# The squared feed-forwards' up projections: chunks 4 and 5 with both products of a high part side by side in two banks

## The edit

Chunks 4 and 5 of both squared feed-forwards' up projections go through `dense_beside` too, so that they take two banks each and are folded on DVE, and Relu takes them from `tb`. The bank counter is set on behind the down projection by an expression instead of by 4.

```
-                turn[0] += 4
+                turn[0] += (1 - turn[0]) % 8
...
             opened("up0", "n1", (6, 0, 5, 1), lambda: token_sums(1))
-            dense("up0", 6, first=4)
-            dense_beside("up0", 16, first=6)
+            dense_beside("up0", 16, first=4)
             down("down0", 32, HT["up0"], 2)
...
             opened("up1", "n3", (6, 0, 5, 1), lambda: token_sums(3))
-            dense("up1", 6, first=4)
-            dense_beside("up1", 16, first=6)
+            dense_beside("up1", 16, first=4)
             down("down1", 32, HT["up1"], 2)
...
                         o = bank[made[(name, i)][0]]
-                        if opened and i < 6:
+                        if opened and i < 4:
                             full(act, (name, i))
...
                 for i in range(17):
-                    if 6 <= i < 16:
+                    if 4 <= i < 16:
                         fold(name, i)
```

## The computation

```
for layer in range(DEPTH):
    ...
    hn = rms_norm(h, norm_mlp_g[layer])
    h = h + jnp.square(jax.nn.relu(hn @ mlp_w1[layer])) @ mlp_w2[layer]
return rms_norm(h, final_norm_g)
```

## The kernel as it stood

| | |
|---|---|
| time, three runs | 1210.66, 1211.06, 1213.13 us; median 1211.06 us |
| the profiled execution | 1211.06 us, its span 1209.3 us |
| PE busy, of the span | 97% |
| POOL / ACT / DVE busy | 78% / 56% / 49% |
| up 0, chunks 4 and 5 | from 145.28 us of the span |
| up 1, chunks 4 and 5 | from 425.41 us of the span |

### Profiler output for the unedited kernel

How to read it: one execution, slowest core, us unless ns; L and a number is a source line. 1 busy time by engine, 2 the same in 40 slices (tenths; PEclk the granted TensorE clock), 3 DMA queues, 4 the chain that set the end, 5 groups by cost and what they waited for, 6 DMA issues and landing times.

```text
span 1209.3 us, 19396 instructions
## 1 busy us (share of the span) xinstructions
PE 1175.0 (97%) x7328; PEld 1029.9 (85%) x7328; DVE 598.1 (49%) x1142; ACT 678.4 (56%) x944; POOL 939.1 (78%) x746
## 2 busy tenths in 40 slices
PE   6999999999989999999999999999999999999997
PEld 6888988888968998888898888888887988888885
DVE  4754354211585244221372746777405575777602
ACT  5664555353665554435446556676536665767631
POOL 6856879889933879988888545999897974999894
PEclk9999999999999999999999999999999999999999
DMA  8743545545531445554655233565564642565551
GB/s 313 225 158 124 172 143 209 193 155 187 196 105 59 152 147 211 199 174 175 217 175 174 105 140 131 200 232 205 174 209 140 220 164 72 208 219 198 203 180 35
DMA packets 33273, 208.50 MB, mean 172 GB/s; under 512 B 3448, under 2 KB 7672, under 8 KB 8744
## 3 DMA queue, kind: packets, MB, share of 16 engines
q1 hardware_dynamic: 29728, 198.17, 46.7%
q10 hardware_dynamic: 3464, 9.19, 2.3%
HBM read 206.29 MB, written 1.59 MB: 172 GB/s over the span
## 4 chain that ended last, share of the span: by engine, by line
POOL 56%; issue 21%; PE 21%; DVE 1%; POOLq 0%; DVEq 0%; ACT 0%
POOL w_lo L2741 56%; PE bank L401 6%; PE bank L297 3%; PE bank L299 3%; PE bank L298 3%; PE bank L403 3%; PE bank L358 0%; PE bank L1150 0%; PE bank L361 0%; DVE arena L2643 0%; PE bank L1180 0%; POOLq L2738 0%; PE bank L1230 0%; PE bank L1250 0%; PE bank L466 0%
## 5 line engine op out<-in xcount | busy, mean ns | idle before, releaser
L2741 POOL TENSOR_TENSOR w_lo<-raw,w_hi 128x512 fp32r<-128x512 f32 x740 | 936.4, 1305 | 252.2 <-ACT w_hi L1278 252.0
L1278 ACT ACTIVATE w_hi<-raw 128x2048 fp32r<-128x2048 f32 x185 | 352.3, 1911 | 159.8 <-DMA raw<-stream 72.0
L401 PE MATMUL bank<-xs,w_hi 128*128 128x512 f32 x960 | 339.4, 399 | 0.0
L403 PE MATMUL bank<-xs,w_lo 128*128 128x256 f32 x960 | 269.6, 281 | 0.0
L401 PEld LDWEIGHTS bank<-xs,w_hi 128*128 128x128 f32 x960 | 180.4, 188 | 44.8
L403 PEld LDWEIGHTS bank<-xs,w_lo 128*128 128x128 f32 x960 | 181.4, 189 | 0.0
L586 PE MATMUL bank<-hT,w_hi 128*128 128x512 f32 x512 | 181.0, 399 | 0.0
L297 PE MATMUL bank<-xs,w_hi 128*128 128x256 f32 x576 | 165.6, 288 | 3.5 <-POOL w_lo L2741 1.2
L298 PE MATMUL bank<-xs,w_hi 128*128 128x256 f32 x576 | 162.9, 283 | 0.0
L299 PE MATMUL bank<-xs,w_lo 128*128 128x256 f32 x576 | 162.9, 283 | 0.0
L588 PE MATMUL bank<-hT,w_lo 128*128 128x256 f32 x512 | 143.8, 281 | 0.0
(11 more groups left out here) (345 smaller groups left out, 1687.4 us busy)
## 6 DMA issues: line engine op xcount, KB each, us to landing
raw<-stream SPq DMA_DIRECT2D x185, 1024.0 KB, 4.9
arena<-ln_rows ACTq DMA_DIRECT2D x5, 1024.0 KB, 5.0
arena<-vec_scratch ACTq DMA_DIRECT2D x8, 256.0 KB, 6.3
con<-consts SPq DMA_DIRECT2D x1, 1288.0 KB
h<-x SPq DMA_DIRECT2D x2, 512.0 KB, 7.7
out<-h SPq DMA_DIRECT2D x4, 256.0 KB, 2.4
con<-pool_mat ACTq DMA_DIRECT2D x1, 768.0 KB, 6.3
vec_scratch<-vec_row ACTq DMA_DIRECT2D x1, 512.0 KB
```

What stands on the lines that cost most here:

```text
L401: mm(o[j][:, :], hi[:, k, s], xs[:, k, :, :].rearrange("p a t -> p (a t)"), start=(k == tiles_in[0]), stop=False, skip_group_check=True)
L403: last = mm(o[j][:, 0:T], lo[:, k, s], xs_hi[:, k, :], start=False, stop=(k == tiles_in[-1]), skip_group_check=True)
L1278: af(w_hi[:, c % CUT].rearrange("p a b -> p (a b)"), raw[:, c % RAW, :], ACT.Copy)\
L2741: ins = nc.gpsimd.tensor_tensor(w_lo[:, slot_c].rearrange("p a b -> p (a b)")[:, part], raw[:, slot_r, part], w_hi[:, slot_c].rearrange("p ...
```

## Timing with the edit

The edit cost 0.87% of the run time.

The changed kernel is slower: 1222.4 us in the median of six runs (1218.72 to 1225.96), against 1210.89 for the kernel before (1210.57 to 1213.13), a ratio of 1.0087 with a 95% interval of 1.0072 to 1.0102. The forecast was 1223.2. The profiled execution took 1225.85 us, its span is 1224.1. One thing is odd from the start: the runs of the changed kernel spread over 7 us, those of the kernel before over 2.6.

What follows compares the result with a forecast made beforehand. TensorE (PE), busy 97% of the span, was taken as the bound. 1211.06 us plus 9.42 for two bank waits plus 2.74 for the clock gave 1223.2 us, range 1219.9 to 1226.4.

Steps and rivals of the forecast that it cites:

- The wait: Before chunk 5 in both up projections: PE stalls 4.84 us for bank 5, until VectorE subtracts hidden chunk 2's low part.
- the forecast 4.71 us: Chunk 6's later start in each up projection at full clock, quicker chunks counted; 9.42 us for two.
- What costs nothing: Folds on VectorE (1.29 us a pair), delayed low parts and later bank claims were costed at nothing.
- the holders differ, but all are older than the claim: Stages behind the down projection claim the same banks as before, so no new wait was expected there.
- The clock: PE's clock falls in part during both chunk 5 stalls, priced 0 to 2.7 us each; chance of this forecast 0.48.
- the middle, 1.37: Clock price taken per chunk 5 stall, between 0 and 2.7 us; about 2.7 us for both.
- the rival's 2.7: Clock falls in both chunk 5 stalls and returns as late as at the start: 2.7 us each, 1225.9 us; chance 0.25.
- After 2.28 us without a load: At 368.50 us PE's next weight load took 0.19 us, read as no clock fall; evidence for the 1220.5 us case.
- Nor is the loss made good later: PE stays busy through both down projections and later waits depend on PE, so no stall time returns.
- the waits that the rival had in view: Downstream PE waits, largest group 3.2 us, absorb the loss: near 1218.8 us or less; chance 0.04.
- The rival of the free bank: Bank 5 is free in time before chunk 5, so PE does not stop: 1210.7 us; chance 0.05.
- The gain: Chunks 4 and 5 side by side save 0.10 us each, 0.40 us over four chunks.

Runs made afterwards that it cites:

- Half of the change: Changed kernel, but chunk 4 stays in one bank in the old form and only chunk 5 goes side by side: 1222.31 us, 1.007.
- the wait alone: Kernel before, with PE also waiting in front of chunk 5 until hidden chunk 2 left its bank; no side by side product or fold added: 1225.8 us, 1.0112.
- the spare bank: Changed kernel with chunk 5 in banks 7 (outside the round) and 6, chunk 6 in 5 and 0: 1211.94 us, 1.0002.
- the norm later: Changed kernel with VectorE computing the norm's scale behind step 4 instead of step 2: 1218.22 us, 1.0052.
- the filled kernel: Changed kernel plus 38 unused products of 256 columns into bank 7, ahead of chunk 5's claim in both up projections: 1220.3 us, 1.0072.
- the changed kernel again: Changed kernel, unaltered, timed a second time in another group: 1224.03 us, 1.01.
- the filled kernel again: Changed kernel with the 38 unused products in front of chunk 5, timed a second time in another group: 1221.53 us, 1.0071.
- both kernels with the new order: Eight products of 512 columns, then eight of 256 per tile, instead of alternating: on the changed kernel using bank 7, 1205.39 us; on the kernel before, 1206.2 us.
- the other order of the banks: Changed kernel with the opened hidden chunks' bank list (5, 6, 0, 1) instead of (6, 0, 5, 1): 1211.47 us, 0.9996.
- the kernel before with the new order: Kernel before with eight products of 512 columns, then eight of 256 per tile, instead of alternating: 1206.2 us, 0.9948.

## Looking back

### Why the prediction was right, and where it was not

**The wait.** Right in place, releaser and size. Chunk 4 to chunk 5 is 10.52 us in up 0 where 155.77 - 145.28 = 10.49 was forecast; PE restarts 0.11 us behind VectorE where 0.09 was taken from the earlier trace rows; with the clock held up, chunk 4 to chunk 6 lost the forecast 4.71 us. The argument that decided it was who reads the bank last and where that instruction stands in its engine's written order. Half of the change and the wait alone each give the loss, and the spare bank takes it away.

**What costs nothing.** Right inside the feed-forwards: folds, the low parts behind them and the later claims brought no other idle time (PE's gapless 160 of 160 us with the spare bank). Not quite right behind them. The forecast let the stages behind claim freely ("the holders differ, but all are older than the claim"); yet one wait in the attention layer between the feed-forwards is 0.36 us longer, about as much as the 0.40 that the quicker chunks give.

**The clock.** The fall was forecast in both waits and came in both, some 2.2 us before the restart in up 0 and 2.8 in up 1. The term that was too small is its price: "I take the middle, 1.37". Measured as chunk 5 above its time at full speed, it was 2.08 and 1.82 in one profile and 2.7 twice in the other, and with the wait alone, the norm later and half of the change between 1.5 and 2.6: in all ten waits of 3.2 us and more it lay above the middle, and in one profile at the rival's 2.7. The reason given for the middle, that the fall would come only some 2 us before the restart, takes the time of the fall for the price: the granted clock stayed at 0.50 for 4.6 and 4.0 us after PE was at work again, and where the fall came after the restart (440.26 against 438.75 with the norm later) 1.5 us were lost all the same. The Trainium skill, "TensorE: Matmul & The Clock Gate", section "What's actually happening", says that the low clock is the default and activity lifts it. The trace agrees as far as the return goes: the clock came back only with PE at work, 4.6 us into chunk 5. The evidence for no fall was weaker than it looked, too: "After 2.28 us without a load" the clock did not fall in the kernel before, but in five other profiles it fell just behind this same gap (last section).

**What gave it back.** The forecast had only the clock on top of the wait, which by the prices of the two profiles would make 1224.4 to 1225.9; the median is 1222.4. One way in which time comes back is the quick pitch behind a restart, seen in one of the two profiles of the changed kernel. There the sentence "Nor is the loss made good later" failed, and not by the waits that the rival had in view: PE's work itself got shorter. In the forecast 5.654 stood as a fixed property of the two products; it is one of two. The quickest runs, 1218.72 and 1219.11 us, point the same way without a profile: they lie below the 1220.5 of the wait at full speed, although their mean granted clock is 0.994, where it is 0.999 in the filled kernel without a fall. So that 1223.2 lies so near the median is in part luck: as far as the profiles show, two terms were off in opposite directions, a clock too cheap and a gain not seen.

**The rival of the free bank.** Its refusal stands, but one sentence in it was wrong: "even with the 2.2 us of the norm's scale out of its way it would end near 153.4". ACT's copy was left out; the experiment shows the subtraction ending 2.04 us behind the start of the product (153.41 against 151.37), where 0.69 for the product and 0.69 for the subtraction were counted. That 153.41 looks like the forecast's 153.4 is chance: everything lies 0.78 us earlier in that execution (chunk 4 starts at 144.50 instead of 145.28). The sentence so promised 0.7 us too much for that edit.

**The gain.** The 0.40 us from quicker chunks can be read in the timeline but not in the time, also without the wait. More lay in the order of the products.

### What to carry to other kernels

When a chunk claims more banks, write out who holds each bank and where its last reader stands in its engine's order, for every claim that moves earlier, not only for the new ones: here a round of seven moved one wait by one chunk and that, with the clock's fall behind it, was the result. Price an idle gap of TensorE as the gap plus the slow stretch behind it (1.5 to 2.7 us here for gaps of 3.2 us and more, nothing for one of 1.2), and look for a bank outside the round, or an order in which the oldest holder stands in the next bank. Where an engine is busy throughout, the order of its own instructions is worth a try before their number: grouping equal products gave 0.52%, putting them side by side in these two chunks nothing measurable.

### What the runs showed of the hardware that was not expected

**Two pitches for one program.** Alternating products of 512 and 256 columns go at 0.3533 us a pair or at 0.3467, for a whole gapless stretch of some 140 us. The quick one was seen only behind a restart from a bank wait with idle time: in both feed-forwards in two profiles, in one of two in a third, in neither in two more. It was not seen in the kernel before, with the idle products, or with the spare bank, where PE enters the stretch without such a wait, nor with the wait alone, where a chunk in one bank lies between the wait and the stretch. Over 768 columns at 2.4 GHz (0.3200) the overhead is 33.3 or 26.7 ns a pair; the grouped order has 0.3491 (5.587 / 16), 29.1 ns, without any wait. The Trainium skill, "TensorE: Matmul & The Clock Gate", section "Wait — 56ns, not 53.3ns?", gives about 2.5 ns a product over its columns, for matmuls back to back. Here, where every product has a weight load of its own, it is 13 to 17, and the measurement decides. What picks the pitch at a restart stays open.

**The clock falls in stages that were not changed.** Eight of the twelve profiles have such a fall; the kernel before, the filled kernel's first profile, the spare bank and the norm later have none. In five (the wait alone, the changed kernel again, the filled kernel again, and both kernels with the new order) it came between 366.7 and 376.2 us, where PE starts again behind the longest wait of L297. That wait is 1.9 or 2.3 us long in every profile; the fall came between 0.04 us before and 0.80 us behind the restart. In the changed kernel again, where the clock fell at 372.73:

```profile
372.77 0.55 PE L297 MATMUL bank<-hT,w_hi 128*128 128x256 f32 x1 [2.26 <-issue]
```

In four (the changed kernel both times, half of the change, the other order of the banks) it fell between 677 and 692, 2.2 to 2.8 us after the first of eight products with 4 active rows each (`4*128` in the timeline, L1038 in the changed kernel), with no idle time of PE in the profile. In two (half of the change, the kernel before with the new order) it fell near 1027 and 1012, behind gaps of 1.25 and 0.4 us. The filled kernel and the two with the new order have no idle time in front of chunk 5, so that is not needed for such a fall. The other profiles pass the same places without one: what decides it in one execution stays open.
